# Pacing the weight stream: a piece is issued when the piece two before it has landed

### What does this kernel compute?

```python
u = rms_norm(h, norm1_w)
proj = u @ w_in                    # 2048 x 6152
hm = mlstm_chunkwise(...)          # 4 heads, gates, short causal conv before it
ha = dilated attention             # 8 heads, three patterns, QK norm, rotary
h = h + concat(hm, ha) @ w_out     # 2048 x 2048
u2 = rms_norm(h, norm2_w)
h = h + (silu(u2 @ w_gate) * (u2 @ w_up)) @ w_down     # 2048 x 5632 twice, 5632 x 2048
```

### What was edited?

SyncE waits, ahead of the issue of each piece p from 16 on, until piece p-2 has landed in all of its 16 parts. The wait stands ahead of the wait for the slot. At most two pieces are then under way. Pieces 0 to 15, the slots, the order of the pieces and all other engines stay as they are.

```diff
 NEG = -1e30
+
+PACED_FROM, PACED_BY = 16, 2
...
             for p in range(N_PIECES):
+                if p >= PACED_FROM:
+
+                    sp.wait_ge(piece_landed[SLOT[p - PACED_BY]], 16 * LANDING[p - PACED_BY])
                 wait_slot(SLOT[p], BEFORE[p], p <= A_LAST[SLOT[p] - A0_SLOT] if A0_SLOT <= SLOT[p] < KEY_SLOT else False)
                 slot = piece_at(SLOT[p])
```

### What does the profiler show before the change?

One profiled execution on the slowest core, in us unless ns is written; L12 is line 12 of the kernel. 1 busy time (PEld: TensorE's weight loads), 2 busy tenths in 40 slices (PEclk: granted clock), 3 DMA queues, 4 the chain that ended last, 5 costly groups with the idle time before them and its releaser, 6 DMA issues.

```text
span 564.5 us, 7142 instructions; the slowest of 8 cores (560.3 to 564.5 us)
## 1 busy us (share of the span) xinstructions
PE 457.5 (81%) x3086; PEld 252.4 (45%) x3086; DVE 113.9 (20%) x230; ACT 101.9 (18%) x188; POOL 26.2 (5%) x34
## 2 busy tenths in 40 slices
PE   1999999999999999999996667766766666657575
PEld 1999577877877857345332222212221222212122
DVE  2862753666343000120000000000000000000001
ACT  3841642444423212001000000000000000000000
POOL 0360000100000000120000000000000000000000
PEclk9999999999999999999999998899999999999999
DMA  8999999999999999999999999999999999999992
GB/s 237 325 343 341 336 344 326 346 338 342 336 340 329 338 340 341 345 337 333 329 338 340 344 341 340 331 340 340 344 340 341 333 339 341 336 342 343 331 341 97
DMA packets 26557, 186.08 MB, mean 330 GB/s; under 512 B 3104, under 2 KB 3488, under 8 KB 4256
## 3 DMA queue, kind: packets, MB, share of 16 engines
q1 hardware_dynamic: 26304, 185.57, 97.0%
q10 hardware_dynamic: 224, 0.07, 0.1%
HBM read 185.37 MB, written 0.26 MB: 329 GB/s over the span
## 4 chain that ended last, share of the span: by engine, by line
DMA 48%; PE 45%; DVE 4%; ACT 1%; issue 1%; POOL 0%; SPq 0%; DVEq 0%
PE bank L798 13%; DMA raw_x<-weights 12%; DMA raw_b<-weights 12%; DMA area_a<-weights 11%; PE bank L767 7%; DMA raw_own<-weights 7%; PE bank L768 6%; PE bank L769 6%; DMA raw_late<-weights 6%; PE bank L823 3%; PE bank L813 3%; DMA raw<-weights 2%; PE bank L872 2%; PE bank L1072 1%; PE bank L863 1%; DVE area_c L1231 1%
## 5 line engine op out<-in xcount | busy, mean ns | idle before, releaser
L798 PE MATMUL bank<-raw_late,area_c 128*64 128x512 f32 x276 | 68.0, 610 | 28.2 <-DMA raw_late<-weights 28.2
L798 PE MATMUL bank<-raw_x,area_c 128*64 128x512 f32 x200 | 50.5, 625 | 16.4 <-DMA raw_x<-weights 16.2
L1486 DVE COPY area_e<-bank 128x512 f32<-128x512 f32 x11 | 7.6, 692 | 269.2 <-PE bank L798 269.2
L749 ACT ACTIVATE area_e<-bank 128x512 f32<-128x512 f32 x11 | 6.6, 597 | 252.9 <-PE bank L798 252.9
L798 PE MATMUL bank<-raw,area_c 128*64 128x512 f32 x160 | 38.4, 601 | 17.0 <-DMA raw<-weights 17.0
L798 PEld LDWEIGHTS bank<-raw_late,area_c 128*64 128x64 f32 x276 | 18.4, 137 | 71.3 <-issue 43.0
L798 PE MATMUL bank<-raw_b,area_c 128*64 128x512 f32 x120 | 29.4, 601 | 14.2 <-DMA raw_b<-weights 14.2
L798 PEld LDWEIGHTS bank<-raw_x,area_c 128*64 128x64 f32 x200 | 13.4, 141 | 47.1 <-issue 23.9
L767 PE MATMUL bank<-u_store,w_hi 128*128 128x256 f32 x64 | 19.4, 304 | 12.3 <-DVE w_lo L1210 12.3
L798 PEld LDWEIGHTS bank<-raw,area_c 128*64 128x64 f32 x160 | 10.4, 136 | 41.8 <-issue 22.6
L798 PE MATMUL bank<-area_a,area_c 128*64 128x512 f32 x80 | 19.3, 601 | 8.8 <-DMA area_a<-weights 8.8
(11 more groups left out here) (244 smaller groups left out, 630.9 us busy)
## 6 DMA issues: line engine op xcount, KB each, us to landing
raw_x<-weights SPq DMA_DIRECT2D x45, 1024.0 KB, 31.9
raw<-weights SPq DMA_DIRECT2D x39, 1024.0 KB, 32.6
raw_late<-weights SPq DMA_DIRECT2D x39, 1024.0 KB, 33.5
raw_b<-weights SPq DMA_DIRECT2D x27, 1024.0 KB, 30.8
area_a<-weights SPq DMA_DIRECT2D x14, 1024.0 KB, 33.1
raw_own<-weights SPq DMA_DIRECT2D x7, 1024.0 KB, 33.6
raw_x<-xw SPq DMA_DIRECT2D x2, 1024.0 KB, 11.5
raw<-weights SPq DMA_DIRECT2D x2, 512.0 KB, 10.2
```

Of the source, the lines that this page charges most:

```text
L798: mm = pe.matmul(ps[T * k:T * k + T, :], tile(k), w[:, k, :], start=start and T * k >= added, stop=stop, skip_group_check=added > 0)
L1486: dve.tensor_copy(up_sb, bank[ffn_bank(g, 1)][:, :]).then_inc(up_copied, 1)
```

### How fast was the old version?

| what | value |
|---|---|
| time, median of 3 runs | 562.85 us |
| profiled execution, slowest core (span) | 564.5 us |
| spans of the 8 cores | 560.3 to 564.5 us |
| TensorE busy | 457.5 us (81%) |
| VectorE, ScalarE, GpSimd busy | 113.9, 101.9, 26.2 us |
| moved by DMA | 186.08 MB, mean 330 GB/s |
| weight queue, share of 16 engines | 97.0% |
| chain that ended last | DMA 48%, PE 45%, DVE 4% |

### What was predicted before the run?

The prediction took the weight stream as the bound, with most turnarounds hidden and 2 to 3 us lost as fast engines no longer run ahead: 562.85 + 2.5, about 565.5 us, range 560 to 588 us.

### What happened to the run time?

New time over old: 1.0926, so slower.

With the pacing the kernel took 615.87 us in the median of 5 runs (614.87 to 622.95), beside 564.25 us for the kernel before in the same comparison: 1.0926 times as long, 95% interval 1.0907 to 1.0945, or 51.6 us more. That is 0.33 us for each of the 158 paced pieces.

The account below looks back on a forecast made before the run.

Parts of the forecast that it names:

- What bounds the kernel: Where the change acts: the weight stream, DMA engines at a share of 0.99 to 1.00 moving 337 to 342 GB/s.
- The backlog: Weight pieces queued at the DMA engines, about ten under way, 31.9 us issue to landing; cutting to about 6 gains nothing.
- The turnaround of 2.0 to 2.5 us: Added per piece in the weight stream: last part landed, SyncE wakes, issues, first bytes; estimated at 2.0 to 2.5 us.
- a slack of 0.6 to 1.1 us: Per piece: piece p-1 gives engines not ahead 3.08 us of work during the turnaround, so most turnarounds are hidden.
- Fast engines that may no longer run ahead: DMA engines held back to slow ones: 0.01 to 0.02 us for each of 158 pieces, 2 to 3 us.
- The rival: Turnaround plus part spread exceeds 3.08 us: 0.3 us uncovered per piece, about 610 us; slower by over 2%: 0.32.

### Why was the prediction wrong?

The kernel took 615.87 us where 565.5 us were predicted, with a range up to 588 us; no more than a small loss was forecast.

**The main cause.** Two pieces under way are too few, because the next one is issued only when the slowest of 16 parts has landed, and on engines that have run dry its first packets start about 2.2 us after that (median): the faster engines have by then used up the piece in between. In the mean an engine then stands idle for 0.16 us more per piece than before and needs 666 instead of 391 ns for the first packet; a piece takes 3.44 instead of 3.11 us of engine time, and 158 paced pieces lose 52 us. With a third piece under way the engines are back at 341 GB/s and 3.11 us, and cores at a granted clock of 0.98 to 1.00 at 557 to 561 us, as in the kernel before. With one piece under way the kernel took 870.7 us. The idle time and the slow first packets add up to the whole loss; how much of it is due to the late release is said at the end of this part.

**What bounds the kernel: right.** The prediction took the weight stream as the bound, at 337 to 342 GB/s. The loss is the stream's (298 to 311 GB/s). On the level that the stream had before, the Trainium skill (HBM Reference, Specifications (TRN2)) gives about 358 GB/s as the share of a core whose neighbour on the same stack streams, too; the 337 to 342 GB/s of the traces are 5% under that, and slices of 0.25 us in the bursts of the kernel with one piece under way, at 426 to 459 GB/s, are above it.

**The backlog was never on the path: right.** Issue to landing fell from 31.9 to 6.9 us, near the 6 us predicted, without any gain; with three under way it was 9.2 us at no loss.

**The turnaround of 2.0 to 2.5 us: right in size, set against the wrong cover.** Idle engines started the new piece 2.2 us after its issue. The failed step is the next one: that the piece in between gives every engine that is not ahead 3.08 us of work, which leaves a slack of 0.6 to 1.1 us and hides most turnarounds. At the release nearly every engine is ahead of the slowest one, which gives the release. The first part of the piece in between lands 2.00 us after it and the last 3.43 us after it (2.00 plus the spread of 1.42 us), so the cover is 2.0 to 3.4 us and not 3.08, against a need of 2.2 us and a slow first packet. For the fast engines there is no slack, and the turnaround is in part uncovered on nearly every piece.

**Fast engines that may no longer run ahead, at 0.01 to 0.02 us for each piece: the mis-sized term.** The loss was 0.33 us for each piece, some twenty times as much. The parts of a piece had landed 6.4 us apart in the kernel before, two pieces' time; the change pressed that to 1.4 us. The trace of the kernel before held this spread, and the prediction never looked at it. But the cap alone is free: at three under way the spread was held to 2.6 us without loss. It costs where it meets the turnaround.

**The first packet: a term that was missing.** It took 666 ns after a late release, and 714 ns with one piece under way. An engine that had run dry is not needed for it: with two under way 63% of the first packets followed the part before without idle time, and they were as slow. They took 1.09 us when they started 1.0 to 1.5 us after the last issue and 0.39 us, as in a full queue, at 3.0 to 3.4 us. So the term is best read as the same turnaround, met inside a packet instead of ahead of it. The Trainium skill (DMA: Bandwidth & Descriptors, Latency and other measured facts) states about 600 ns to the first byte for transfers issued from SyncE, and an HBM access of 0.2 us on average and 2 us at high load. This case's traces show more for the first: 1.26 us in the median from issue to the first packet on idle engines with nothing else under way, and 2.2 us beside a piece in flight; they have no row for a single HBM access.

**The rival was priced well and weighted badly.** A turnaround that with the spread of the parts exceeds 3.08 us, by 0.3 us for each of 158 pieces, was put at 610 us. That is the mechanism and nearly the time, but all outcomes slower by over 2% together had a chance of 0.32. The forecast itself set the turnaround alone against the 3.08 us of a piece, when the spread adds to it: 2.2 + 1.4 is already more than 3.08.

**How much of it is the release.** With the same two megabytes under way but each piece issued and released as two halves of its columns, the pacing cost 3.5% instead of 9.3%, against the same halves unpaced. A delay of 0.30 us between release and issue, made by one small DMA, cost 7.4 us against the same DMA placed behind the issue. One of 0.9 to 1.0 us, made by three, cost 31.3 us against the same three behind, but only about 22 us (3.9% of the kernel before) against the paced kernel without them, as the three behind made that kernel faster by some 8 us for a reason that is open. So more than half of the 52 us is due to the late, coarse release; what makes the other 20 us with halves is open. Releasing a piece before all parts of an earlier one have landed was not tried.

### What carries over to other kernels?

When transfers are throttled to n under way, compare the whole loop (release by the slowest part, issue, first packets, slow first packet, transfer, spread of the parts) with n times the time of a transfer, and keep a full transfer of margin: here the loop alone was 5.0 us and a piece 3.1, yet two pieces (6.2 us) lost 9%, and three (9.3 us) lost nothing. Read the spread between the first and the last part of a transfer before adding a wait for all of them. A long time from issue to landing in a full queue is no cost, and shortening it is no gain.

### What did the hardware show that was not expected?

- Half-megabyte transfers moved at 229 GB/s when each covered 64 partitions, with the DMA engines at a share of 1.02, and at 311 GB/s with the same pacing when each covered 128. The Trainium skill (SBUF — State Buffer, Door 1: The DMA port swizzle) has partitions 0 to 63 reach 8 of the 16 ports, at about 218 GB/s. The Trainium skill (SBUF — State Buffer, "Can I just issue two DMAs to hit both halves?") says that two such transfers, one for each half, serialize. The trace agrees in size, 5% above the 218, and which port was full it does not show.
- A part of a piece issued shortly before is slow in its first packet only: 714 ns, then 320 ns with one piece under way, and 666 ns, then 366 ns with two, there also on engines that had not been idle.
- Each piece as two transfers of 4 KB rows instead of one of 8 KB rows, with the same bytes and a full queue, cost 2.1% (ratio 1.0177 to 1.0248).
- With a full queue the parts of one piece landed 6.4 us apart, in the mean of the cores; that is two pieces' time between the fastest and the slowest engine when nothing ties them together.
